# The expert stage of a diffusion backbone: one flat sequence of units, a softmax per unit, and all experts summed on TensorE

## The diff under test

- `peer_stage` is written as one unrolled sequence over `tiles * 8` units, with no hardware loops; semaphore waits stand where `drain` stood on VectorE.
- Projection and scores are made three units ahead of the experts and the ranking two ahead, in 14 pieces, one after each dot product.
- The softmax is taken per unit: ScalarE's Exp with the negated maximum as bias and the sum as second output; VectorE inverts it and scales the 16 gates.
- All 16 experts go through TensorE: a diagonal matrix each (4 buffers), accumulated in PSUM over a whole tile of 128 experts, two pairs of banks in turn.
- A ring slot is released by TensorE alone. The gather reads its indices straight from `ids`. `h` has two buffers, `g2` is loaded once for latent and once for context tiles.

```diff
+            for n in range(N):
+                u, e = n // E, n % E
+                if e == 0:
+                    pool.wait_ge(chosen, u + 1)
+                if n >= SLOTS:
+                    pool.wait_ge(summed, n - SLOTS + 1)
+                pool.indirect_dma_start(out=ring[:, n % SLOTS, :], ...
...
+            def add_expert(n):
+                t, first = n // PER_TILE, n % PER_TILE
+                if first == 0 and t >= 2:
+                    pe.wait_ge(total_read, t - 1)
+                pe.wait_ge(diag_ready, n + 1)
+                for b in range(2):
+                    mm = nc.tensor.matmul(k.ps[:, 3 + 2 * (t % 2) + b, :], diag[:, n % NDIAG, :],
+                                          ring[:, n % SLOTS, D + b * BANK:D + (b + 1) * BANK],
+                                          start=first == 0, stop=first == PER_TILE - 1)
+                mm.then_inc(summed, 1)
+            for u in range(3):
+                project(u)
+                turn(u)
+                score(u)
+            for i in range(U):
+                u = i + 3
+                for e in range(E):
+                    if u < U:
+                        if e == 8:
+                            project(u)
+                        if e == 11:
+                            turn(u)
+                        if e == 13:
+                            score(u)
+                    add_expert(i * E + e)
...
+            def exp_best(u):
+                act.wait_ge(chosen, u + 1)
+                if u >= 2:
+                    act.wait_ge(gated, u - 1)
+                nc.scalar.activation(exps[:, u % 2, :], best[:, u % 2, :], ACT.Exp, bias=nmax[:, u % 2:u % 2 + 1],
+                                     accum_out=tot[:, u % 2:u % 2 + 1]).then_inc(exped, 1)
+            def expert(n):
+                u, e = n // E, n % E
+                s = u % 2
+                act.wait_ge(dotted, n + 1)
+                nc.scalar.activation(act_out[:, s, e:e + 1], dot[:, s, e:e + 1], ACT.Gelu).then_inc(gelued, 1)
+                if e == 0:
+                    act.wait_ge(gated, u + 1)
+                act.wait_ge(gelued, n + 1)
+                nc.scalar.activation(weight[:, s, e:e + 1], act_out[:, s, e:e + 1], ACT.Copy, scale=gates[:, s, e:e + 1]).then_inc(weighted, 1)
+                act.wait_ge(weighted, n + 1)
+                if n >= NDIAG:
+                    act.wait_ge(summed, n - NDIAG + 1)
+                nc.scalar.activation(diag[:, n % NDIAG, :], k.ident[:], ACT.Copy, scale=weight[:, s, e:e + 1]).then_inc(diag_ready, 1)
+            for u in range(3):
+                read_q(u)
+                read_qT(u)
+            exp_best(0)
+            for i in range(U):
+                if i + 1 < U:
+                    exp_best(i + 1)
+                for e in range(E):
+                    expert(i * E + e)
+                    if i + 3 < U:
+                        if e == 10:
+                            read_q(i + 3)
+                        if e == 12:
+                            read_qT(i + 3)
...
+            for u in range(2):
+                for level in range(LEVELS):
+                    rank(u, level)
+            invert_total(0)
+            scale_gates(0)
+            for i in range(U):
                 for e in range(E):
...
+                    n = i * E + e
+                    take_dot(n)
+                    if i + 1 < U and e == 0:
+                        invert_total(i + 1)
+                    if i + 1 < U and e == 1:
+                        scale_gates(i + 1)
+                    if i + 2 < U and 1 <= e <= LEVELS:
+                        rank(i + 2, e - 1)
+                    if i and i % PH == 0 and 3 <= e < 5:
+                        end_tile(i // PH - 1, e - 3)
```

More of the change, by code:

```diff
@@ L868, in peer_stage @@
     E = TOPK
-    HALF = E // 2
+    U = tiles * PH
+    N = U * E
+    PER_TILE = PH * E
+    NDIAG = 4
     with ExitStack() as ctx:
@@ L893, in peer_stage @@
+        h = sb("pe_h", [P, 2, D])
+        diag = sb("pe_diag", [P, NDIAG, P])
+        total, x, g2 = sb("pe_total", [P, D]), sb("pe_x", [P, D]), sb("pe_g2", [P, D])
+        iota_in = k.sem("pe_iota_in")
         projected, q_read, q_turned, qT_ready = k.sem("pe_projected"), k.sem("pe_q_read"), k.sem("pe_q_turned"), k.sem("pe_qT_ready")
-        scored, ranked, chosen = k.sem("pe_scored"), k.sem("pe_ranked"), k.sem("pe_chosen")
-        shifted, exped, gated, gate_staged = k.sem("pe_shifted"), k.sem("pe_exped"), k.sem("pe_gated"), k.sem("pe_gate_staged")
+        scored, scores_read, chosen = k.sem("pe_scored"), k.sem("pe_scores_read"), k.sem("pe_chosen")
@@ L901, in peer_stage @@
+        diag_ready, total_read = k.sem("pe_diag_ready"), k.sem("pe_total_read")
+        h_in, x_in, g2_in = [k.sem(f"pe_h_in{s}") for s in range(2)], k.sem("pe_x_in"), k.sem("pe_g2_in")
+        out_ready, stored = k.sem("pe_out_ready"), k.sem("pe_stored")
         dotted, gelued, weighted = k.sem("pe_dotted"), k.sem("pe_gelued"), k.sem("pe_weighted")
+        inverted = k.sem("pe_inverted")
+        did = {n: k.sem(f"pe_{n}") for n in ("top8", "top16", "top_found", "cand_made", "best8", "cand_cut", "best16", "best_found",
+                                             "split", "matched", "picked", "halved")}
@@ L902, in peer_stage, with load_h @@
         block = ctx.enter_context(nc.Block())
-        row = lambda dram, b: dram[bass.ds(b, 1)].rearrange("o p n -> (o p) n")
         @block.sync
         def _(sp):
[L907 to L917, removed]
-            sp.dma_start(iota[:], ins["iota"].partition_broadcast(P)).then_inc(iota_in, 16)
[L920 to L923, removed]
+            def load_h(t):
+                if t >= 2:
+                    sp.wait_ge(dotted, (t - 1) * PER_TILE)
+                sp.dma_start(h[:, t % 2, :], k.h[t]).then_inc(h_in[t % 2], 16)
@@ new lines, in load_g2 @@
+            def load_g2(t):
+                sp.dma_start(g2[:], k.mods[layer, t, 5 * D:6 * D].partition_broadcast(P)).then_inc(g2_in, 16)
+            sp.dma_start(iota[:], ins["iota"].partition_broadcast(P)).then_inc(iota_in, 16)
+            load_h(0)
+            load_h(1)
+            sp.dma_start(x[:], src[0]).then_inc(x_in, 16)
+            load_g2(0)
+            for t in range(tiles):
+                sp.wait_ge(out_ready, t + 1)
+                sp.dma_start(dst[t], x[:]).then_inc(stored, 16)
+                sp.wait_ge(stored, (t + 1) * 16)
+                if t + 1 < tiles:
+                    sp.dma_start(x[:], src[t + 1]).then_inc(x_in, 16)
+                if t + 1 == LAT and t + 1 < tiles:
+                    load_g2(LAT)
+                if t + 2 < tiles:
+                    load_h(t + 2)
@@ L925, in _ @@
         @block.gpsimd
         def _(pool):
[L927 to L937, removed]
+            for n in range(N):
[4 more added lines that the diff above has]
+                    pool.wait_ge(summed, n - SLOTS + 1)
+                pool.indirect_dma_start(out=ring[:, n % SLOTS, :], out_offset=None, in_=ins[f"peer_uv{layer}"],
+                                        in_offset=bass.IndirectOffsetOnAxis(ap=ids[:, u % 4, e:e + 1], axis=0)).then_inc(landed[n % SLOTS], 16)
@@ L939, in _, with project @@
         @block.tensor
         def _(pe):
[L942 to L950, removed]
+            def project(u):
+                t, head = u // PH, u % PH
+                if u >= 1:
+                    pe.wait_ge(q_read, u)
                 for kt in range(KD):
-                    mm = nc.tensor.matmul(k.ps[:, 0, 0:2 * P], hTb[:, kt, :], wq[:, bass.ds(head * (KD * 2 * P) + kt * 2 * P, 2 * P)],
+                    at = head * (KD * 2 * P) + kt * 2 * P
+                    mm = nc.tensor.matmul(k.ps[:, 0, 0:2 * P], hT[:, kt, t * P:(t + 1) * P], wq[:, at:at + 2 * P],
@@ L956, in turn @@
             def turn(u):
-                k.hold(pe, "pe", q_read, u + 2)
-                k.hold(pe, "pe", qT_ready, u + 1)
+                pe.wait_ge(q_read, u + 1)
+                if u >= 1:
+                    pe.wait_ge(qT_ready, u)
                 for c in range(2):
@@ L961, in turn, with score @@
                 mm.then_inc(q_turned, 1)
-            def score(u, head):
-                k.hold(pe, "pe", qT_ready, u + 2)
-                k.hold(pe, "pe", ranked, u + 1)
+            def score(u):
+                head = u % PH
+                pe.wait_ge(qT_ready, u + 1)
+                if u >= 1:
+                    pe.wait_ge(scores_read, u)
                 for c in range(2):
-                    mm = nc.tensor.matmul(k.ps[:, 2, c * P:(c + 1) * P], qT[:, c, :], keys[:, bass.ds(head * 2 * P + c * P, P)],
-                                          start=True, stop=True)
+                    at = head * 2 * P + c * P
+                    mm = nc.tensor.matmul(k.ps[:, 2, c * P:(c + 1) * P], qT[:, c, :], keys[:, at:at + P], start=True, stop=True)
@@ L970, in score @@
                 mm.then_inc(scored, 1)
[L972 to L1000, removed]
-                            turn(u)
```

(113 more changed lines are left out.)

178 lines of the change are left out of this document (18 added, 160 removed).

## What the kernel has to compute

```python
q = (h @ w_q).reshape(bsz, length, 8, 2, 128)
s = jnp.einsum('blhcd,hcnd->blhcn', q, sub_keys)
s_top, i_top = lax.top_k(s, 16)
cand_s = (s_top[..., 0, :, None] + s_top[..., 1, None, :]).reshape(bsz, length, 8, 256)
cand_i = (i_top[..., 0, :, None] * 128 + i_top[..., 1, None, :]).reshape(bsz, length, 8, 256)
best_s, best_pos = lax.top_k(cand_s, 16)
best_i = jnp.take_along_axis(cand_i, best_pos, axis=-1)
gate = jax.nn.softmax(best_s, axis=-1)
...
act = jax.nn.gelu(jnp.einsum('btd,bted->bte', hb, u_tab[ib]), approximate=False)
return jnp.einsum('bte,bted->btd', gb * act, v_tab[ib])
```

## Where the time went without the edit

| | value |
|---|---|
| kernel time, median | 5443.22 us |
| span of the profiled execution | 5447.9 us |
| bytes moved by the gather (queue 0) | 1342.26 MB |
| PE busy | 3781.7 us, 69% |
| DVE busy | 3911.8 us, 72% |
| ACT busy | 1579.3 us, 29% |
| POOL busy | 1817.2 us, 33% |
| VectorE dot products | x1280, 1544.4 us, 1223 ns each |
| VectorE multiply and add of odd experts | x640, 819.1 us, 1280 ns each |
| instruction queue | 47 packets, 0.77 MB |
| instructions executed | 49284 |

### One profiled run, no edit

How to read it: one execution, slowest core, us unless ns; L and a number is a source line. 1 busy time by engine, 2 the same in 40 slices (tenths; PEclk the granted TensorE clock), 3 DMA queues, 4 the chain that set the end, 5 groups by cost and what they waited for, 6 DMA issues and landing times. The chain is left out here.

```text
span 5447.9 us, 49284 instructions
## 1 busy us (share of the span) xinstructions
PE 3781.7 (69%) x10158; PEld 1845.5 (34%) x10158; DVE 3911.8 (72%) x7176; ACT 1579.3 (29%) x4501; POOL 1817.2 (33%) x1574
## 2 busy tenths in 40 slices
PE   8699967896566666666666555699945666666554
PEld 1266456643322222322222211356532222222211
DVE  0243089822899999999999977315559999999876
ACT  0121023301233333333333333104313333333333
POOL 0000055400254444444545444000004444445443
PEclk9899988997787777777888777899977777677777
DMA  7411100034599999999999999310148999999998
GB/s 295 151 47 56 70 3 1 10 141 172 213 411 412 399 413 405 409 400 412 411 404 412 398 422 422 131 47 2 62 189 340 411 402 412 408 405 409 402 422 354
DMA packets 222591, 1537.07 MB, mean 282 GB/s; under 512 B 25758, under 2 KB 26526, under 8 KB 53662
## 3 DMA queue, kind: packets, MB, share of 16 engines
q0 software_dynamic: 184320, 1342.26, 59.8%
q1 hardware_dynamic: 38188, 193.75, 9.5%
HBM read 1511.50 MB, written 24.41 MB: 282 GB/s over the span
## 5 line engine op out<-in xcount | busy, mean ns | idle before, releaser
L979 PE MATMUL ps<-pe_ring,pe_diag 128*128 128x512 f32 x2560 | 1680.2, 796 | 1099.9 <-ACT pe_diag L1044 1099.3
L936 POOL DMA_INDIRECT pe_ring<-in_peer_uv,pe_idx x1280 | 1503.3, 1174 | 1098.0 <-PE ps L979 496.0
L1171 DVE CUSTOM_DVE_ANT_0 pe_ring<-pe_ring,pe_h 128x1024 f32<-128x1024 f32 x1280 | 1544.4, 1223 | 199.2 <-DMA pe_ring<-in_peer_uv,pe_idx 118.2
L979 PEld LDWEIGHTS ps<-pe_ring,pe_diag 128*128 128x128 f32 x2560 | 559.0, 238 | 2080.4 <-issue 2077.1
L1143 DVE SCALAR_TENSOR_TENSOR pe_acc<-pe_ring,pe_weight,pe_acc 128x1024 f32<-128x1024 f32 x640 | 819.1, 1280 | 11.1 <-ACT pe_weight L1039 9.6
L1037 ACT ACTIVATE pe_act<-pe_dot 128x1 f32<-128x1 f32 x1280 | 259.6, 203 | 1875.4 <-DVE pe_dot L1171 1873.9
L934 POOL COPY pe_idx<-pe_ids 128x8 uint32 x160 | 87.4, 546 | 1636.4 <-DVE pe_ids L1120 891.5
L952 PE MATMUL ps<-wq,pe_hTb 128*128 x1280 | 408.0, 488 | 179.7 <-ACT pe_hTb L1024 113.6
L952 PEld LDWEIGHTS ps<-wq,pe_hTb 128*128 128x128 f32 x1280 | 316.4, 254 | 321.8 <-issue 260.9
L1039 ACT ACTIVATE pe_weight<-pe_act,pe_gate 128x1 f32<-128x1 f32 x1280 | 376.8, 294 | 41.6
L1044 ACT ACTIVATE pe_diag<-ident,pe_weight 128x128 f32<-128x128 f32 x640 | 256.9, 401 | 123.0 <-ACT pe_weight L1039 122.4
(11 more groups left out here) (208 smaller groups left out, 4147.9 us busy)
## 6 DMA issues: line engine op xcount, KB each, us to landing
ada_w<-in_ada_w SPq DMA_DIRECT2D x24, 2048.0 KB, 7.4
pe_ring<-in_peer_uv,pe_idx POOLq DMA_INDIRECT x1280, 11.2
y<-in_w_xbc SPq DMA_DIRECT2D x24, 512.0 KB, 3.6
ip_wz<-in_w_z SPq DMA_DIRECT2D x4, 2048.0 KB, 7.9
so_w<-in_ssd_out_w SPq DMA_DIRECT2D x4, 2048.0 KB, 20.9
n_x<-x_scratch SPq DMA_DIRECT2D x16, 512.0 KB, 9.0
ap_w<-in_w_qk SPq DMA_DIRECT2D x16, 512.0 KB, 3.5
z_scratch<-ip_zs SPq DMA_DIRECT2D x24, 256.0 KB, 2.0
```

The source lines that it names most:

```text
L936: pool.indirect_dma_start(out=ring[:, e % SLOTS, :], out_offset=None, in_=ins[f"peer_uv{layer}"], in_offset=bass.IndirectOffsetOnAxis(ap=i ...
L979: mm = nc.tensor.matmul(k.ps[:, 3 + n, :], diag[:, e // 2 % 2, :], ring[:, e % SLOTS, D + n * BANK:D + (n + 1) * BANK], start=e == 0, stop ...
L1171: V.tensor_tensor_reduce(out=ring[:, e % SLOTS, 0:D], in0=ring[:, e % SLOTS, 0:D], in1=h[:], scale=1.0, scalar=0.0, op0=ALU.mult, op1=ALU. ...
```

## Measured

Change in run time: -3.7%.

The changed kernel takes 5240.18 us (median of four runs, 5236.69 to 5250.29); the kernel before, run beside it, 5445.61 us. The ratio is 0.9626, 95% interval 0.9612 to 0.9641: 205 us less. The profiled execution spans 5239.5 us against 5447.9.

The account below looks back on a forecast made before the run. The prediction took the gather of expert rows to bound the expert stage, at 39.8 us per unit. Gains of 120 us (idle gather), 75 (rate) and 10 (g2), less 10 (uneven flow), led to 5245 us, range 5195 to 5340.

Parts of the forecast that it names:

- the late start: Before each layer's experts: ranking two heads ahead instead of eight removes most of the gather's idle time; 60 us per layer, 120 us.
- bound by the gather, not by an engine: Expert stage: the gather of expert rows is the limit, DMA share 0.99 at 409 GB/s; floor 39.8 us per unit.
- off the path: Expert stage: additions dropped from VectorE were said to bring no time, as the gather's floor of 39.8 us per unit stays.
- The rate term: Where ranking and experts run together: gather rate may rise from 409 towards 421 GB/s, 3% of about 2600 us, 75 us.
- g2: Loads of this vector in the expert stage: twice instead of ten times, about 10 us gained.
- uneven flow: Expert stage: an uneven flow takes back some 10 us of the gain.
- the three terms: Steady stretches of the expert stage: 75 us from the gather's rate, 10 from fewer g2 loads, less 10 for uneven flow.
- the rival priced at 5,900 us: Expert stage: TensorE stays on a mixed clock, 2.6 us per expert, 48 us per unit; no own chance, slower overall 0.10.
- the weaker rival: Expert stage: unrolled code, fetched while the DMA engines are full, stalls engines some us per unit; no chance of its own.

## Afterwards

### Why the prediction was right, and where one step was wrong

The forecast was 5245 us and the measured time 5240. The total holds, but one step missed, two terms were off in opposite directions by some 20 us each, and 11 us came from a part that the change doesn't touch; that they cancel is luck.

**The main cause: the gather's idle time ahead of each layer's experts.** The old kernel ranked eight heads before its first dot product, with the 8-slot ring full and the DMA engines idle; the changed one ranks two. The forecast priced this at 60 us per layer, 120 in all. From first projection to first dot product the two layers took 101.3 and 99.6 us before and take 24.1 and 25.1 now, 152 us less. Holding VectorE for 60 us at that place in the changed kernel raised the time by 113 us (105 in the profiled execution) and shortened the stretches of dot products by 12 us, as the ring had filled. So the term measures 152 less 12, 140 us: the mechanism was right, its size 20 us too small. The idle share had been counted over three windows of 20 us only; the next one (4100 to 4120 us) still had a DMA share of 0.55, another 9 us idle, and the one before them 0.87, another 3. The 208 us between the profiled spans are thus 140 for the late start, 54 for the steady stretches (42, and the 12 that the full ring had given the old kernel), 11 for the stages ahead and 3 for the rest.

**The step that failed: "bound by the gather, not by an engine", with VectorE's additions "off the path".** That holds in the last tile of a layer, not in the tiles beside which the next one is ranked, eight of the ten. There VectorE set the pace in the old kernel. These are two of its waits from 1600 to 3000 us before the change:

```profile
DVE pe_ring L1171 <- issue: 22.5, 34, 0.7
...
DVE pe_ring L1171 <- DMA pe_ring<-in_peer_uv,pe_idx: 2.7, 5, 1.0
```

It waited 2.7 us of 1400 for a gather, and was busy for 1304 us; the rest was pauses under a microsecond. Of its 118.2 us of waits for the gather 112 lay in the last tiles. It lagged so far that landed rows stood in the ring: the dot products of the last tile took 313 us in either layer, less than the 318.6 us that their bytes need at 422 GB/s. Its sums, one at the end of each unit, followed each other every 40.8 us inside a ranked tile (timeline, kernel before):

```profile
2477.64 1.22 DVE L1150 TENSOR_TENSOR pe_acc<-pe_acc,ps 128x1024 f32<-128x1024 f32 x1 [0.28 <-issue]
...
2518.50 1.22 DVE L1150 TENSOR_TENSOR pe_acc<-pe_acc,ps 128x1024 f32<-128x1024 f32 x1 [0.40 <-PEq L984]
...
2559.30 1.22 DVE L1150 TENSOR_TENSOR pe_acc<-pe_acc,ps 128x1024 f32<-128x1024 f32 x1 [0.40 <-PEq L984]
```

The six inner units of a ranked tile took 40.94 us each on the mean, against 40.43 in the changed kernel and 39.8 that 16 experts need at 422 GB/s: 0.5 us per unit, 25 us in all. As much was lost at the edges of tiles. There VectorE ended the tile, made the softmax of the whole next tile and copied `h`, and no dot product started for 7.9 us behind the unit's sum:

```profile
1760.66 1.22 DVE L1150 TENSOR_TENSOR pe_acc<-pe_acc,ps 128x1024 f32<-128x1024 f32 x1 [0.39 <-PEq L984]
...
1769.74 1.22 DVE L1171 CUSTOM_DVE_ANT_0 pe_ring<-pe_ring,pe_h 128x1024 f32<-128x1024 f32 x1 [0.42 <-issue]
...
1770.00:1780.00 10.00, 8.74 (x22) 4.15 (x21) 10.00 (x15) 5.33 (x18) 3.90 (x4) 0.90 0.68 243
```

The gather slackened behind it: 243 GB/s over the next 10 us. The last unit of a tile and the first of the next took 88.1 us together, against 84.4 in the changed kernel, 30 us over eight edges; some 9 of them are g2's. In the other units of the last tiles, whose rows had partly landed already, the old kernel was 16 us the faster.

The DMA share of 0.99 looked like a limit, yet it stood beside 408 GB/s and not 422. Nor were all eight slots in flight: from issue to landing a gather took 11.2 us, about four and a half times the pace of 2.55 us per expert. In the changed kernel it takes 15.4 us, about six times.

```profile
pe_ring<-in_peer_uv,pe_idx POOLq DMA_INDIRECT x1280, 11.2
...
pe_ring<-in_peer_uv,pe_ids POOLq DMA_INDIRECT x1280, 15.4
```

In the changed kernel VectorE's waits for the gather from 1600 to 3000 us come to 467.8 us:

```profile
DVE pe_ring L1130 <- DMA pe_ring<-in_peer_uv,pe_ids: 467.8, 537, 2.4
```

No single part of VectorE's work was the cause. With the odd experts put back on it the time rose by 21 us, half of that in stages the change doesn't touch. The old ranking (five lumps, drains, copies) alone gave 5242 us, no change. The two together with a sum per unit, g2 for each tile, the tile ended in the old order and the late start gave 5404 us, VectorE's waits for the gather fell to 11.9 us and the time from issue to landing to 12.5 us. The same ranking that cost nothing alone made the stretches of dot products 14 us longer there. Work on VectorE costs little or nothing while it waits for the gather anyway, and costs most when those waits are used up.

**The rate term.** The forecast had 75 us from 409 rising to 421 GB/s, with 10 more for g2 and 10 less for an uneven flow. The rate, in which the tile's own loads and store are counted, rose to 416 or 417 only: it dips at times, and units of 40.9 us stand between those of 39.9. What makes these dips no run shows. The stretches of dot products became 42 us shorter though the ring began them nearly empty; against the changed kernel with VectorE held, where they began with a full ring, the old ones were 54 us longer. That is 21 us less than the three terms together. Put back step by step: 23 us for odd experts and g2, 3 for the sum per unit and the order at the edges of tiles, 14 for the old ranking; 14 us stay with what wasn't tried (hardware loops, the softmax of a whole tile with its copies, the copy of `h`). The softmax and the copies fill part of the 7.9 us at each edge, so they are likely to be in it, but no run shows it.

**g2.** The forecast had 10 us for loading this 0.5 MB vector twice instead of ten times; in fact it is loaded three times, twice in layer 0 and once in layer 1. No run put it back alone. Beside the late start and the odd experts the seven further loads made the eight edges of ranked tiles 9 us longer together, 1.3 us for each load, which is what 0.52 MB takes at 421 GB/s (1.25 us) and agrees with the forecast. The plain times give 4 us beyond its companions, inside the scatter of the runs.

**TensorE, the rival priced at 5,900 us.** The rival was that with all experts on it TensorE stays at a mixed clock and becomes the limit; the forecast was 2.4 GHz and no limit. The granted clock is 0.98 in the ranked middle; its pause between experts is 0.51 us and four records take 1.98 us, against 3.75 us for four in a stretch of the kernel before where the granted clock was 0.63. With one of the two matmuls per expert left out the time was 5245 us and TensorE's busy time in the middle 19% less, so TensorE isn't the limit by any margin that these runs can measure.

**Unrolled code, the weaker rival.** It was to stall the engines for some us per unit. The instruction queue moves 1.62 MB in 99 packets instead of 0.77 MB in 47, yet a unit inside a ranked tile takes 40.4 us, less than before; that the 1 us which some units take beyond 39.9 comes from there isn't excluded. From 1600 to 3000 us none of VectorE's listed waits is anything but the gather and, for 6.7 us, ScalarE's Exp.

**The ceiling.** The last tile ran at 422 GB/s before and at 420 after, with TensorE's work doubled and VectorE's lessened. The Trainium skill, in "DMA: Bandwidth & Descriptors", section "Where 436 GB/s comes from", puts the ceiling of the sixteen ports into SBUF at 435 GB/s and reports 425 GB/s for a large transfer; the 420 to 424 GB/s of these windows agree. The same section says that for transfers between HBM and SBUF the HBM side, about 358 GB/s, binds; here, with one core running, the trace shows 416 over a whole stage, and the measurement decides.

**What stays open.** The stages ahead of the expert stage, the same source in both kernels, ended 11 us earlier in the profiled execution of the changed kernel (1265.4 against 1276.5 us) and anywhere from 1263.6 to 1276.7 in the variants. That is luck of a kind that no run here explains. The late start gave 20 us more than forecast and the steady stretches 21 us less, so those two cancelled, and the 11 us came on top. Open too are the dips of the gather's rate and the last 14 us of the steady stretches.

### What to carry to other kernels

Where a DMA share of 0.99 stands beside an engine that is over 90% busy, look at that engine's waits before naming the DMA as the limit: if it hardly ever waits for a landing, it sets the pace. The time from issue to landing tells the same: it grew from 11.2 to 15.4 us when VectorE no longer held the gather back. A ring of buffers hides little at the head of a stage (12 of 120 us here), so the preparation that must precede the first consumer is priced almost in full; cut it to what the first few items need. Look at the edges of tiles apart from the middle: here they lost as much as all the inner units. And once an engine has slack, parts of its work aren't to be put back only one at a time: each alone then shows little or nothing, though together they were the limit.

### What was not expected of the hardware

- With one of two matmuls per expert left out TensorE's granted clock fell from 0.98 to 0.77 and the mean record rose from 622 to 852 ns, so it was still busy for 1173.61 of 1700 us against 1447.79. Busy time of TensorE said little about its work: half of the sums took 77% of the busy time (1928.4 against 2491.4 us over the kernel).
- GpSimd's issue of one gather was logged at 1077 ns in the changed kernel and at 1344 ns with the odd experts on VectorE, for the same instruction and data. Spans on that engine are rough, and with VectorE waiting for the gather in both kernels the time hardly followed them.
